# Branch products C and B of a gated merge from fp32 to three fp32r passes of hi and lo parts, with small matmuls in TensorE's waits and a stored result in eight parts

### Which function is being tuned?

```python
def half_ffn(x, mod, g, w_up, w_down):
    h = modulated_norm(x, g, mod[:, 0], mod[:, 1])
    a, b = jnp.split(h @ w_up, 2, axis=-1)
    return x + FFN_RES * mod[:, 2][:, None] * ((jax.nn.silu(a) * b) @ w_down)

def merge_branches(ys, gates, w_branch, w_out):      # ys: A, B, C, each (tokens, 512)
    m = gates[:, :, 0] * (ys[0] @ w_branch[0])
    for nb in range(1, N_BRANCH):
        m = m + gates[:, :, nb] * (ys[nb] @ w_branch[nb])
    return m @ w_out

def trunk_layer(x, c, lw, token_mix):
    mod = (jax.nn.silu(c) @ w_ada + b_ada).reshape(c.shape[0], N_SUB, 3, D_MODEL)
    x = half_ffn(x, mod[:, 0], g_norm[0], w_ff_up[0], w_ff_down[0])
    h = modulated_norm(x, g_norm[1], mod[:, 1, 0], mod[:, 1, 1])
    ua, va, qb, kb, vb, lfb, qc, kc, vc, ic, lfc, oc, gates = project_in(h, w_in, ...)
    ya = spatial_gate(ua, va, w_s, b_s)              # branch A
    yb, hc, state = token_mix(qb, kb, vb, lfb, qc, kc, vc, ic, lfc)   # B: attention, C: mLSTM
    yc = oc * hc
    x = x + mod[:, 1, 2][:, None] * merge_branches((ya, yb, yc), gates, w_branch, w_out)
    x = half_ffn(x, mod[:, 2], g_norm[2], w_ff_up[1], w_ff_down[1])
    return x, va, state
```

### Which lines change?

The products of branches C and B are made of three fp32r passes. ScalarE and VectorE split the branch inputs (4 blocks of 544 columns each) and, block by block, the branch weights (512 columns, the "side" jobs); the hi parts of the weights go to an unused quarter of one slot of the weight ring and the lo parts over the weights themselves. Branch A stays in fp32. TensorE gets extra small matmuls whose results nobody reads: 24 at the start, 2 after each of the first vector products, 3 ahead of the last sum of squares of a norm, 5 ahead of the spread of its roots and 7 behind it. The last store goes block by block. Two buffers (merged_hi, w_hi_out) move.

```diff
-LAST_MERGE = Schedule(FILL_B, FILL_L, [2 * KD, sum(FILL_BLOCKS[FILL_B:]) - 2 * KD])
+LAST_MERGE = Schedule(FILL_B, FILL_L, [KD, KD, sum(FILL_BLOCKS[FILL_B:]) - 2 * KD])
...
-JOBS += [("merge", i) for i in range(3 * KD)]
+for _i in range(3 * KD):
+    JOBS += [("merge", _i)] + ([("side", _i)] if _i >= KD else [])
...
+            if kind == "side":
+                name = f"{'acb'[i // KD]}{i % KD // 2}"
+                s, o, spare = slot_of(l, name), 2 * UP_BLOCK + i % 2 * 512, 3 * UP_BLOCK + i % 2 * 512
+                return (name, W[s][:, o:o + 512], WR[slot_of(l, "a1")][:, spare:spare + 512], WR[s][:, o:o + 512])
...
+        YH = over("branch_in_hi", o_tv + 4 * 512, 4, T)
+        YL = {b: over(f"branch_in_lo_{b}", i * 4 * T, 4, T) for i, b in ((1, "b"), (2, "c"))}
...
-            sp.wait_ge(s_xup, KD + L * 3 * KD)
-            sp.dma_start(out["y"], X[:]).then_inc(s_out, 16)
-            sp.wait_ge(s_out, 16)
+            for k in range(KD):
+                sp.wait_ge(s_xup, KD + (L * 3 - 1) * KD + k + 1)
+                sp.dma_start(out["y"][:, k, :], X[:, k, :]).then_inc(s_out, 16)
+            sp.wait_ge(s_out, 16 * KD)
...
+            def keep_warm(n):
+
+                p = un.k % 2
+                pe.wait_ge(s_dr[p], un.d[p].value())
+                for _ in range(n):
+                    mm(G[:, 2 * p, 0:HALF], ident, cst[:, 0:HALF], True, True)
+
             def norm_sums_behind(unit_done, ada_done):
 
                 for k in range(unit_done - 2 if unit_done < KD - 1 else KD - 3, unit_done - 1 if unit_done < KD - 1 else KD):
+                    if k == KD - 1:
+                        keep_warm(3)
                     if k >= 0:
                         norm_sum(k, ada_done)
 
             def norm_roots(n, ada_done):
 
                 pe.wait_ge(s_ada, ada_done)
+                keep_warm(5)
                 pe.wait_ge(s_rsx, n + 1)
                 mm(TB[:, 0, :], ones, RS[:, 0:NP], True, True)
                 mm(TB[:, 1, 0:NS], ones, RS[:, NP:T], True, True).then_inc(s_rs, 1)
+                keep_warm(7)
...
-                    if what.startswith("branch"):
+                    if what[0] == "b" and what[-1] in "cb":
+                        b = what[-1]
+                        if m == h == k == 0:
+                            pe.wait_ge(s_yl, 8 * l + (4 if b == "c" else 8))
+                        side = "side", "acb".index(b) * KD + m
+                        hi, lo = split_in(l, side) if k == 0 else piece(l, side)[2:]
+                        last = thirds(G[:, 2 + h, 0:HALF], hi[:, k * P:(k + 1) * P], lo[:, k * P:(k + 1) * P], k, h,
+                                      k == 0, end, of=(YH, YL[b]))
+                    elif what.startswith("branch"):
...
+            pe.wait_ge(s_zero, 1)
+            zeros = QS.rearrange("p a s h t -> p (a s h t)")
+            for _ in range(24):
+                mm(G[:, 0, 0:HALF], zeros[:, 0:P], zeros[:, 0:HALF], True, True)
             pe.wait_ge(s_cst, 16)
             pe.wait_ge(s_cond, 1)
...
                 if n >= 1:
                     features(n - 1)
+                keep_warm(2)
...
                 fill(l, LAST_MERGE, 0)
                 turn_back(1)
-                pe.wait_ge(s_ybs, 2 * (l + 1))
                 fill(l, LAST_MERGE, 1)
+                fill(l, LAST_MERGE, 2)
...
+                def branch_hi(y):
+                    for k in range(4):
+                        ac.activation(YH[:, k, :], y[:, k, :], ACT.Copy).then_inc(s_yh, 1)
+
+                ac.wait_ge(s_outa, outs.value())
+                branch_hi(YC)
...
+                    if u == FILL_B + 1:
+                        ac.wait_ge(s_ybs, 2 * (l + 1))
+                        branch_hi(YB)
...
+                def branch_lo(b, y, at):
+
+                    for k in range(4):
+                        ve.wait_ge(s_yh, 8 * l + at + k + 1)
+                        ve.tensor_tensor(YL[b][:, k, :], y[:, k, :], YH[:, k, :], ALU.subtract).then_inc(s_yl, 1)
+
+                branch_lo("c", YC, 0)
...
+                    if u == FILL_B + 1:
+                        branch_lo("b", YB, 4)
```

More of the change, by code:

```diff
@@ L196, in fill_job, with next_jobs @@
     return "merge", "acb".index(what[-1]) * KD + m
-def next_job(u):
+def next_jobs(u):
     what, _, h = FILLS[u]
     kind, i = fill_job(u)
-    if h or what.startswith("branch") or (kind, i + 1) not in JOB:
-        return None
-    return kind, i + 1
+    if h or what.startswith("branch"):
+        return []
+    return [job for job in ((kind, i + 1), ("side", i + 1)) if job in JOB and (job[0] == "side") <= (kind == "merge")]
 def quad_tick(n):
@@ L444, in build @@
         OUT_HI = [over(f"w_hi_out{i}", o, 1024) for i, o in
-                  enumerate([o_f + 1024 * i for i in range(4)] + [1024 * i for i in range(4)])]
-        MTH = over("merged_hi", o_tv, KD, T)
+                  enumerate([o_tv, o_tv + 1024, 8 * T, 8 * T + 1024] + [1024 * i for i in range(4)])]
+        MTH = over("merged_hi", o_f - 512, KD, T)
         MTL = over("merged_lo", o_m, KD, T)
@@ L591, in build @@
         s_xr = [sem("x_loaded0"), sem("x_loaded1")]
+        s_yh = sem("branch_in_hi_done")
+        s_yl = sem("branch_in_lo_done")
         s_mth = sem("merged_hi_done")
@@ L1546, in read @@
                                       scale=0.5).then_inc(s_fa, 1)
-                    if next_job(u):
-                        hi_part(l, next_job(u))
+                    hi_part(l, *next_jobs(u))
             ac.dma_start(X[:], d["x"]).then_inc(s_x, 16)
@@ L1893, in lo_fills @@
                 for u in units:
-                    if next_job(u):
-                        lo_part(l, next_job(u))
+                    lo_part(l, *next_jobs(u))
             def biased(n):
```

### What did one profiled run look like?

How to read it: one execution, slowest core, us unless ns; L and a number is a source line. 1 busy time by engine, 2 the same in 40 slices (tenths; PEclk the granted TensorE clock), 3 DMA queues, 4 the chain that set the end, 5 groups by cost and what they waited for, 6 DMA issues and landing times.

```text
span 3261.4 us, 54153 instructions
## 1 busy us (share of the span) xinstructions
PE 3118.3 (96%) x23518; PEld 2792.9 (86%) x23518; DVE 1155.1 (35%) x1941; ACT 826.8 (25%) x1221; POOL 138.5 (4%) x269
## 2 busy tenths in 40 slices
PE   5999999999999998999989999999999999899998
PEld 4999997867677898999989999887676778899998
DVE  3332333335432334333343323342444223433333
ACT  3221224232331122212222212242324212222121
POOL 0000000000311000000000000000003120000000
PEclk8999999999999999999999999999999999999999
DMA  5344432101258432342223444312022683222212
GB/s 240 132 173 160 155 123 95 70 30 57 77 175 269 139 118 78 128 157 104 91 78 130 165 172 146 128 53 91 26 75 63 202 283 98 106 78 85 98 69 77
DMA packets 117725, 390.82 MB, mean 120 GB/s; under 512 B 12672, under 2 KB 63200, under 8 KB 99184
## 3 DMA queue, kind: packets, MB, share of 16 engines
q1 hardware_dynamic: 99456, 338.36, 29.3%
q0 software_dynamic: 14432, 34.09, 3.1%
q10 hardware_dynamic: 3600, 14.91, 1.2%
HBM read 373.62 MB, written 13.69 MB: 119 GB/s over the span
## 4 chain that ended last, share of the span: by engine, by line
PE 88%; DVE 4%; DMA 3%; ACT 3%; issue 1%; SPq 0%; ACTq 0%; DVEq 0%
PE g L838 78%; PE q L838 5%; PE tb L838 4%; DMA w<-in_w_up 2%; DMA area<-in_w_ada 1%; ACT area L1732 1%; DMA area<-in_cache_v 1%; ACT area L1738 0%; DVE w_lo L1932 0%; DVE w_rest L1890 0%; ACT w_hi L1460 0%; DVE area L1859 0%; PE tb L841 0%; ACT w_hi_fill L1517 0%; SPq L703 0%
## 5 line engine op out<-in xcount | busy, mean ns | idle before, releaser
L838 PE MATMUL g<-h_hi,w_hi 128*128 128x272 f32 x2784 | 584.4, 291 | 26.4 <-DVE h_lo L1876 12.2
L1460 ACT ACTIVATE w_hi<-w 128x1024 fp32r<-128x1024 f32 (+2 forms) x232 | 266.2, 1147 | 1267.6 <-PE g L838 929.9
L838 PE MATMUL g<-h_hi,w_lo 128*128 128x272 f32 x2784 | 578.9, 289 | 0.0
L838 PE MATMUL g<-h_lo,w_hi 128*128 128x272 f32 x2784 | 575.7, 288 | 0.0
L1932 DVE TENSOR_TENSOR w_lo<-w,w_hi 128x1024 fp32r<-128x1024 f32 (+2 forms) x232 | 309.9, 1336 | 523.4 <-ACT w_hi L1460 520.1
L838 PEld LDWEIGHTS g<-h_hi,w_hi 128*128 128x128 f32 x2784 | 440.1, 190 | 45.7 <-ACT area L1469 29.0
L838 PEld LDWEIGHTS g<-h_lo,w_hi 128*128 128x128 f32 x2784 | 438.9, 189 | 0.0
L838 PEld LDWEIGHTS g<-h_hi,w_lo 128*128 128x128 f32 x2784 | 438.0, 189 | 0.0
L838 PE MATMUL g<-h_hi,w_rest 128*128 128x272 f32 x1184 | 344.7, 293 | 0.0
L838 PE MATMUL g<-acts_hi,w_hi 128*128 128x272 f32 x1408 | 294.8, 290 | 0.0
L838 PE MATMUL g<-acts_hi,w_lo 128*128 128x272 f32 x1408 | 291.2, 288 | 0.0
(11 more groups left out here) (297 smaller groups left out, 4124.9 us busy)
## 6 DMA issues: line engine op xcount, KB each, us to landing
w<-in_w_up SPq DMA_DIRECT2D x44, 2048.0 KB, 8.1
w<-in_w_ada SPq DMA_DIRECT2D x32, 2048.0 KB, 8.1
w<-in_w_in SPq DMA_DIRECT2D x16, 2048.0 KB, 8.0
w<-in_w_down SPq DMA_DIRECT2D x16, 1536.0 KB, 7.0
w<-in_w_gate SPq DMA_DIRECT2D x48, 512.0 KB, 5.6
w<-in_w_down SPq DMA_DIRECT2D x16, 1280.0 KB, 5.7
area<-in_cache_k SPq DMA_DIRECT2D x72, 256.0 KB, 3.8
area<-in_cache_v SPq DMA_DIRECT2D x72, 256.0 KB, 4.5
```

The source lines that it names most:

```text
L838: return pe.matmul(o, a, b, start=start, stop=stop, skip_group_check=True, **kw)
L1460: ac.activation(WH[i % 2][:, 0:n], W[place][:, o:o + n], ACT.Copy).then_inc(s_wh, 1)
```

### What were the times without the change?

| what | value |
|---|---|
| time, median of 3 runs | 3263.77 us (3260.23 to 3264.27) |
| profiled execution: its own time | 3263.13 us |
| its span | 3261.4 us |
| PE busy | 3118.3 us, 96% |
| PEld busy | 2792.9 us, 86% |
| DVE busy | 1155.1 us, 35% |
| ACT busy | 826.8 us, 25% |
| DMA | 390.82 MB, mean 120 GB/s |

### What did the forecast say?

The prediction took TensorE, busy for 96% of the span, as the bound. Matmuls -29, waits +10, norms -10, start -2 and store -3 sum to -34 us: 3230 us, range 3214 to 3248.

### What happened to the run time?

Change in run time: -0.31%.

The changed kernel takes 3252.1 us (median; 3245.8 to 3257.48) where the kernel before takes 3260.18 us beside it: a ratio of 0.9969 with a 95% interval of 0.9961 to 0.9978. It is faster by 8 to 10 us. The forecast was 34 us, with a range from 3214 to 3248 us.

What follows compares the result with a forecast made beforehand.

Steps and rivals of the forecast that it cites:

- waits for pages: Branch C beside the page stream in the sample attention: with PE faster, an estimated 3 us more waiting per layer.
- a wait for the split of B's inputs: After the sample attention: only one gate half, 3 us, covers the split, so about 2 us per layer are waited.
- fit into idle ScalarE and VectorE time: Splits of the branch weights into hi and lo parts: claimed to fit into idle engine time, with no us charged.
- The matmul term: C and B, both layers: 256 fp32 matmuls at 0.488 us become three passes at 0.375, 29 us less.
- What page waits and B's split give back: Waits in C beside the page stream and ahead of B's products: 10 us of the matmul saving given back.
- The small matmuls in the norms: Norm gaps with granted clock 0.78 and the products behind: 2 us for each of five norms, 10 us less.
- The store: End of the kernel: with only the last eighth stored behind the last update, 3 us less.
- the start: Start of the kernel: it may give 2 us.
- The strongest way to a slower kernel: Side splits queued with gate splits come 1.5 us late per branch pair, small matmuls delay norms: 3278 us; slower, chance 0.03.

### Why was the prediction wrong?

The direction was right and the size was not: 34 us less was forecast, 8 to 10 were measured. The step that failed is the cost of splitting branch C's inputs into hi and lo parts ahead of the sample attention. It was put at nothing, and it measured 18 us.

- **The main cause is where the split of branch C's inputs stands in VectorE's queue.** The forecast charged C with waits for pages alone (the cached pages that the sample attention streams in). It counted a wait for the split of B's inputs, said of the weight splits that they "fit into idle ScalarE and VectorE time", and had no term for the split of C's inputs. By busy time there is room (VectorE is 36% busy), but the place in the queue decides. The four lo parts wait 4.9 us for ScalarE and take 2.63 us, ahead of two small multiplications (0.40 us) that TensorE needs to start the sample attention. TensorE then waits 4.5 us in each layer and runs about the next hundred matmuls at half its clock: from the last value products of the prompt attention to the end of the first gate behind the scores it takes 16.8 us where it took 7.8. With only these four subtracts moved behind the two multiplications the kernel took 3231.5 us instead of 3252.1, and this stretch 7.8 us again. With the delay kept, but ten useless matmuls in it, it took 3239.3 us and the stretch 12.6 us: the loss is about half wait, half clock. On the order, the Trainium skill, page "TensorE: Matmul & The Clock Gate", section "Architectural detail: the array is 16× 32×32, not 1× 128×128", says that ScalarE and VectorE take their instructions strictly first in, first out; the trace agrees: the two multiplications start at 932.05 us, when the fourth lo part ends.
- **The matmul term was too large by 7 us.** It put an fp32 matmul at 0.488 us, from eight of them in 3.9 us, but these 3.9 us ran to the second matmul of the gate and so held one of the gate's own matmuls. Measured over whole rounds of branch and gate, a product gains 0.094 us in B and 0.081 in C instead of 0.113: 22 us for 256 instead of 29. The 0.375 us for three passes was right in B.
- **What page waits and B's split give back was about right as a sum, not in its parts.** Of the 22 us only 5.8 + 5.0 = 10.8 show in the sample attention and the merge behind it, so about 11 us are given back, where 10 were forecast. Waits for value pages grew by 2.6 and 0.6 us in the two layers, where 3 each were forecast. B's first products wait 2.1 us per layer, as forecast, but in the changed kernel the clock falls behind this wait too, which the forecast left out. The last block of C and the merge of B, which should have gained over 6 us per layer, gain 2.5. With C left in fp32 the kernel took 3235.5 us, so as built C's three passes cost more than they saved.
- **The small matmuls in the norms were right.** 10 us were forecast; without them the kernel took 3262.0 us, 10 more. They keep the granted clock at 1.00 through a gap that had 0.78, and the gap is hardly longer (10.45 against 10.2 us).
- **The store gave more than forecast, and the start less.** The time behind the last update fell from 7.0 to 2.5 us, 4.5 instead of the 3 forecast, but the whole end of the kernel gained 2.9, since part of the last products ran at a lower clock. The start gave 0.6 us and not 2.

With the measured terms the sum is -22 + 11 + 18 - 10 - 1 - 3 = -7 us, near the 8 us between the medians. These terms come from single profiles, and some us of clock differ from one execution to the next, so the agreement is no closer than that. That the kernel with the split moved, at 3231.5 us, comes close to the 3230 forecast is in part luck, since the matmul term alone was off by 7 us. The strongest way to a slower kernel named in the forecast, weight splits that come late for every branch pair, did not happen; the late split was that of C's inputs, once per layer.

### What carries over to other kernels?

Idle time of an engine is not room for more work at any place in its queue: look at what stands next in that queue, who waits for it, and put the new work behind it. A wait on a TensorE-bound path can be paid twice, first as idle time and then as a lower clock (here 4.8 and 4.2 us per layer), and useless matmuls in the wait saved the second half here. When the cost of one matmul is read from starts, count the matmuls between the two starts.

### What did the runs show of the hardware?

- After 4.5 us without work, TensorE's granted clock was 0.50 of full speed, its lower level of 1.2 GHz, and gate matmuls stepped by 0.225 us instead of 0.125. With ten matmuls whose results nobody reads in the same wait, it stayed at 1.00. After the shorter wait of 2.1 us ahead of B's products the first dozen still stepped by 0.125 us, and those behind them by 0.225. This wait did not always end so: it stands ten times in the profiles of the five kernels that split B's inputs, and the granted clock of the 6 us behind it was 0.72 in eight cases and 1.00 in two, one of them in layer 0 with the split of C's inputs moved behind. The Trainium skill, page "TensorE: Matmul & The Clock Gate", Part 1, calls the half clock the default state, which activity lifts; the run with the busy wait agrees, with 1.00 against 0.50 at the same place.
- Going from fp32 to fp32r took longer than a step within fp32r: the first fp32r matmul behind fp32 branch products is followed by the next after 0.33 us (1102.60 to 1102.93) instead of 0.125, and behind three fp32r passes after 0.12 (1116.02 to 1116.14). That difference is part of the 0.094 us per product that three passes gain in B.
